# Query tiles of an input projection: three matmuls per step of 128 rows, or two, one of them over both parts of the weights

**Profile.** How to read it: one execution, slowest core, us unless ns; L and a number is a source line. 1 busy time by engine, 2 the same in 40 slices (tenths; PEclk the granted TensorE clock), 3 DMA queues, 4 the chain that set the end, 5 groups by cost and what they waited for, 6 DMA issues and landing times.

```text
span 602.2 us, 14335 instructions; the slowest of 8 cores (597.0 to 602.2 us)
## 1 busy us (share of the span) xinstructions
PE 556.6 (92%) x4434; PEld 541.1 (90%) x4434; DVE 430.1 (71%) x872; ACT 354.9 (59%) x778; POOL 241.7 (40%) x480
## 2 busy tenths in 40 slices
PE   2888999999998789799999899999999999999994
PEld 1888999999998678799998899999999999999994
DVE  3778574765747748888777583667799999996652
ACT  4687554555556627667666473646666666665540
POOL 3588785685856753741122004500122333220000
PEclk9999999999999969899999898999999999999998
DMA  8672121120111152322432373346466666667631
GB/s 231 211 190 65 29 75 49 43 65 29 32 50 28 33 205 71 106 82 95 163 106 87 72 237 100 115 137 215 135 193 203 207 203 195 200 193 225 205 113 56
DMA packets 25337, 76.00 MB, mean 126 GB/s; under 512 B 3632, under 2 KB 6704, under 8 KB 25136
## 3 DMA queue, kind: packets, MB, share of 16 engines
q1 hardware_dynamic: 25264, 75.09, 40.7%
HBM read 74.24 MB, written 0.84 MB: 125 GB/s over the span
## 4 chain that ended last, share of the span: by engine, by line
PE 58%; DVE 20%; issue 10%; POOL 6%; ACT 2%; DMA 1%; DVEq 1%; SPq 0%; POOLq 0%; ACTq 0%
PE bank L864 7%; DVE blk_lo L1526 7%; PE bank L808 6%; PE bank L809 6%; PE bank L810 6%; DVE conv L1725 4%; PE bank L781 4%; PE bank L783 3%; PE bank L782 3%; PE bank L865 3%; PE turned L927 3%; PE ps_o L954 3%; DVE up L1733 2%; DMA w_raw_first<-in_w_in_units 1%; POOL head_rstd L699 1%
## 5 line engine op out<-in xcount | busy, mean ns | idle before, releaser
L1526 DVE TENSOR_TENSOR blk_lo<-blk_raw,blk_hi 128x1024 fp32r<-128x1024 f32 (+1 forms) x104 | 125.7, 1211 | 16.6 <-ACT blk_hi L1200 16.2
L1200 ACT CAST blk_hi<-blk_raw 128x1024 fp32r<-128x1024 f32 (+1 forms) x108 | 110.3, 1023 | 21.1 <-PE bank L865 18.5
L808 PE MATMUL bank<-wkv_hi,xk_hi 128*128 128x256 f32 x320 | 94.8, 296 | 11.6 <-DVE xk_lo L1417 11.5
L810 PE MATMUL bank<-wkv_hi,xk_lo 128*128 128x256 f32 x320 | 92.0, 288 | 0.0
L809 PE MATMUL bank<-wkv_lo,xk_hi 128*128 128x256 f32 x320 | 92.0, 287 | 0.0
L808 PEld LDWEIGHTS bank<-wkv_hi,xk_hi 128*128 128x128 f32 x320 | 62.7, 196 | 12.9 <-issue 11.9
L770 POOL TENSOR_TENSOR gated<-conv 128x206 f32<-128x206 f32 x22 | 33.0, 1498 | 85.4 <-DVE conv L1727 73.5
L781 PE MATMUL bank<-h_hi,blk_hi 128*128 128x208 f32 x224 | 62.4, 278 | 1.6 <-DVE h_lo L1708 0.9
L809 PEld LDWEIGHTS bank<-wkv_lo,xk_hi 128*128 128x128 f32 x320 | 62.8, 196 | 0.7
L810 PEld LDWEIGHTS bank<-wkv_hi,xk_lo 128*128 128x128 f32 x320 | 62.7, 196 | 0.0
L783 PE MATMUL bank<-h_hi,blk_lo 128*128 128x208 f32 x224 | 62.5, 279 | 0.0
(11 more groups left out here) (260 smaller groups left out, 1849.1 us busy)
## 6 DMA issues: line engine op xcount, KB each, us to landing
blk_raw<-in_blocks SPq DMA_DIRECT2D x100, 512.0 KB, 4.1
w_raw<-in_w_in_units SPq DMA_DIRECT2D x20, 384.0 KB, 3.3
x_raw<-in_x_turned SPq DMA_DIRECT2D x8, 512.0 KB, 7.6
blk_raw<-in_blocks SPq DMA_DIRECT2D x8, 384.0 KB, 3.9
w_raw_first<-in_w_in_units SPq DMA_DIRECT2D x4, 384.0 KB, 7.2
x_raw<-in_mem_turned SPq DMA_DIRECT2D x2, 512.0 KB, 4.5
mem_raw<-in_mem_turned SPq DMA_DIRECT2D x1, 1024.0 KB, 4.8
xq_raw<-in_window_turned SPq DMA_DIRECT2D x1, 832.0 KB, 11.0
```

The source lines that it names most:

```text
L808: nc.tensor.matmul(out, x[0][:, k, :], w_hi[:, k, :], start=k == 0, stop=False)
L810: ins = nc.tensor.matmul(out, x[1][:, k, :], w_hi[:, k, :], start=False, stop=k == KT - 1)
L1200: nc.scalar.copy(blk_hi[:, b % RING, 0:k, :], blk_raw[:, b % RAWS, 0:k, :]).then_inc(blk_hi_done, 1)
L1526: nc.vector.tensor_tensor(blk_lo[:, b % RING, 0:k, :], blk_raw[:, b % RAWS, 0:k, :], f32(blk_hi[:, b % RING, 0:k, :]), ALU.subtract).then_ ...
```

**Timings so far.**

| what | value |
|---|---|
| time, median of 3 runs | 605.1 us (604.47 to 605.86) |
| time of the profiled execution | 603.73 us |
| its span, slowest core | 602.2 us |
| TensorE matmul busy | 556.6 us (92%) |
| TensorE weight load busy | 541.1 us (90%) |
| VectorE, ScalarE, GpSimd busy | 430.1, 354.9, 241.7 us (71, 59, 40%) |
| chain that ended last | TensorE 58%, VectorE 20%, issue 10%, GpSimd 6%, ScalarE 2% |

**Task.**

```python
h = _rmsnorm(x, norm_mix_g)
proj = jnp.einsum('bsd,de->bse', h, w_in)
dq, dk, dv, gq, gk, gv = jnp.split(proj, SPLITS, axis=-1)
```

**Change tried.** In units 0 to 4 a query tile takes two matmuls per step instead of three. The first has 256 moving columns, the high and the low part of the 128 weight columns side by side in one tile, and leaves two sums side by side in the bank; the second adds x_lo·w_hi to the second sum. ScalarE scales the first sum into `nat` as before; then VectorE scales the second and adds it. GpSimd, ScalarE and TensorE wait for that addition (`nat_added`) where they waited for ScalarE. The last unit still takes three matmuls per step and sum, but over all 384 columns at once, where it took three over 128 and three over 256; its weights lie in one tile, so the rounding of its weights is one operation of 384 columns for each step instead of two. The weight tiles lie at other addresses; which of them share space over time stays as it was, except that `raw_mem` moved with them.

```diff
-            kv = 1 if u == GQA_Q_UNIT else u % 2
-            return ((slice(0, P), wq_hi, wq_lo), (slice(P, UNIT_COLS), wkv_hi[kv], wkv_lo[kv]))
+            if u == GQA_Q_UNIT:
+                return ((slice(0, UNIT_COLS), w_last),)
+            return ((slice(0, P), wq), (slice(P, UNIT_COLS), wkv[u % 2]))
+
+        def both_sums(s):
+
+            return s[1] != GQA_Q_UNIT and s[2] in Q_TILES
...
+        def wait_natural(engine, n):
+
+            s = list(PROJ)[n]
+            if both_sums(s):
+                engine.wait_ge(nat_added, FROM_TWO[s] + 1)
+            else:
+                engine.wait_ge(nat_filled, FROM_ONE[s] + 1)
...
                 if n >= 2 and parts[0] == 0:
-                    pe.wait_ge(nat_filled, n - 1)
+                    wait_natural(pe, n - 2)
...
-                        out = ps[n % 2][0:r, col:col + width]
-                        nc.tensor.matmul(out, x[0][:, k, :], w_hi[:, k, :], start=k == 0, stop=False)
-                        nc.tensor.matmul(out, x[0][:, k, :], w_lo[:, k, :], start=False, stop=False)
-                        ins = nc.tensor.matmul(out, x[1][:, k, :], w_hi[:, k, :], start=False, stop=k == KT - 1)
-                    col += width
+                    if both_sums(("proj", u, t)):
+                        both = ps[n % 2][0:r, 0:2 * width].rearrange("p (s c) -> p s c", s=2)
+                        nc.tensor.matmul(both, x[0][:, k, :], w[:, :, k, :], start=k == 0, stop=False)
+                        ins = nc.tensor.matmul(ps[n % 2][0:r, width:2 * width], x[1][:, k, :], w[:, 0, k, :], start=False, stop=k == KT - 1)
+                    else:
+                        out = ps[n % 2][0:r, 0:width]
+                        nc.tensor.matmul(out, x[0][:, k, :], w[:, 0, k, :], start=k == 0, stop=False)
+                        nc.tensor.matmul(out, x[0][:, k, :], w[:, 1, k, :], start=False, stop=False)
+                        ins = nc.tensor.matmul(out, x[1][:, k, :], w[:, 0, k, :], start=False, stop=k == KT - 1)
...
+                elif kind == "proj" and both_sums((kind, *what)):
+                    u, t = what
+                    n, r, width = PROJ[kind, u, t], rows_of(t), P if t in Q_TILES else 2 * P
+                    dve.wait_ge(nat_first, FROM_TWO[kind, u, t] + 1)
+                    nc.vector.scalar_tensor_tensor(natural(u, t)[0:r, 0:width], ps[n % 2][0:r, width:2 * width], rstd[0:r, t:t + 1],
+                                                   natural(u, t)[0:r, 0:width], ALU.mult, ALU.add).then_inc(nat_added, 1)
```

More of the change, by code:

```diff
@@ L269, in numbered, with numbered_in @@
     return {s: n for n, s in enumerate([s for s in STEPS if s[0] in kinds])}
+def numbered_in(names):
+    return {s: n for n, s in enumerate(names)}
 PROJ = numbered("proj")
@@ L317, in build @@
         xq_hi, xq_lo = at("xq_hi", [P, KT, WIN], F32R, 64), at("xq_lo", [P, KT, WIN], F32R, 70.5)
-        wq_hi, wq_lo = at("wq_hi", [P, KT, P], F32R, 77), at("wq_lo", [P, KT, P], F32R, 81)
-        wkv_hi = [at(f"wkv_hi{s}", [P, KT, 2 * P], F32R, 85 + 16 * s) for s in range(2)]
-        wkv_lo = [at(f"wkv_lo{s}", [P, KT, 2 * P], F32R, 93 + 16 * s) for s in range(2)]
+        wq = at("wq", [P, 2, KT, P], F32R, 93)
+        wkv = [at(f"wkv{s}", [P, 2, KT, 2 * P], F32R, 77 + 24 * s) for s in range(2)]
+        w_last = at("w_last", [P, 2, KT, UNIT_COLS], F32R, 93)
         w_raw = at("w_raw", [P, 2, 2, UNIT_COLS], F32, 117)
@@ L345, in build @@
         blk_hi, blk_lo = at("blk_hi", [P, RING, KT, P], F32R, 0), at("blk_lo", [P, RING, KT, P], F32R, 16)
-        blk_raw = at("blk_raw", [P, RAWS, KT, P], F32, 85)
+        blk_raw = at("blk_raw", [P, RAWS, KT, P], F32, 77)
         mem_raw = at("mem_raw", [P, KT, N_MEM], F32, 56)
@@ L349, in build @@
         mk_hi, mk_lo = at("mk_hi", [P, KT, N_MEM], F32R, 32), at("mk_lo", [P, KT, N_MEM], F32R, 40)
-        raw_mem = at("raw_mem", [P, 2, N_MEM], F32, 77)
+        raw_mem = at("raw_mem", [P, 2, N_MEM], F32, 93)
         nat_sq = at("nat_sq", [P, UNIT_COLS], F32, 167.5)
@@ L429, in build @@
         mem_diag, mem_spread, mem_row_done = sem("mem_diag"), sem("mem_spread"), sem("mem_row_done")
-        proj_done, nat_filled = sem("proj_done"), sem("nat_filled")
+        proj_done, nat_filled, nat_first, nat_added = sem("proj_done"), sem("nat_filled"), sem("nat_first_sum"), sem("nat_added")
         head_squared, head_summed, head_mean, head_rstd_done, head_scaled, head_normed, roped, v_split = (
@@ L496, in w_slices @@
         def w_slices(u):
-            kv = 1 if u == GQA_Q_UNIT else u % 2
-            return ((slice(0, P), wq_hi, wq_lo), (slice(P, UNIT_COLS), wkv_hi[kv], wkv_lo[kv]))
+            if u == GQA_Q_UNIT:
[3 more added lines that the diff above has]
+            return s[1] != GQA_Q_UNIT and s[2] in Q_TILES
+        FROM_TWO = numbered_in([s for s in PROJ if both_sums(s)])
+        FROM_ONE = numbered_in([s for s in PROJ if not both_sums(s)])
+        def wait_natural(engine, n):
[4 more added lines that the diff above has]
+                engine.wait_ge(nat_filled, FROM_ONE[s] + 1)
         def mem_values(values, b):
@@ L628, in weight_hi @@
                 for j, k in enumerate((2 * i, 2 * i + 1)):
-                    for cols, hi, _ in w_slices(u):
-                        ins = nc.gpsimd.tensor_scalar(hi[:, k, :], src[:, j, cols], gain(G_MIX, k), 1.0, ALU.mult, ALU.mult)
+                    for cols, w in w_slices(u):
+                        ins = nc.gpsimd.tensor_scalar(w[:, 0, k, :], src[:, j, cols], gain(G_MIX, k), 1.0, ALU.mult, ALU.mult)
                 ins.then_inc(w_hi_done, 1)
@@ L706, in _ @@
                     if u in DIFF_UNITS:
-                        pool.wait_ge(nat_filled, n + 1)
+                        wait_natural(pool, n)
                     else:
@@ L799, in proj @@
                      for z in ((xq_hi, xq_lo) if t in Q_TILES else (xk_hi, xk_lo))]
[L800 to L806, removed]
-                        out = ps[n % 2][0:r, col:col + width]
-                        nc.tensor.matmul(out, x[0][:, k, :], w_hi[:, k, :], start=k == 0, stop=False)
-                        nc.tensor.matmul(out, x[0][:, k, :], w_lo[:, k, :], start=False, stop=False)
-                        ins = nc.tensor.matmul(out, x[1][:, k, :], w_hi[:, k, :], start=False, stop=k == KT - 1)
-                    col += width
+                cols, w = w_slices(u)[0 if t in Q_TILES else 1]
+                width = cols.stop - cols.start
+                for k in parts:
+                    if first and k % 2 == 0:
+                        pe.wait_ge(w_split, u * W_PIECES + k // 2 + 1)
+                    if both_sums(("proj", u, t)):
[7 more added lines that the diff above has]
+                        ins = nc.tensor.matmul(out, x[1][:, k, :], w[:, 0, k, :], start=False, stop=k == KT - 1)
                 if parts[-1] == KT - 1:
@@ L842, in mem_block @@
                     if b < 2:
-                        pe.wait_ge(nat_filled, n_proj - 1 + b)
+                        wait_natural(pe, n_proj - 2 + b)
                     if b >= 2:
@@ L1165, in weight_hi @@
                 for j, k in enumerate((2 * i, 2 * i + 1)):
-                    for cols, hi, _ in w_slices(u):
-                        ins = nc.scalar.activation(hi[:, k, :], src[:, j, cols], ACT.Copy, scale=gain(G_MIX, k))
+                    for cols, w in w_slices(u):
+                        ins = nc.scalar.activation(w[:, 0, k, :], src[:, j, cols], ACT.Copy, scale=gain(G_MIX, k))
                 ins.then_inc(w_hi_act, 1)
@@ L1225, in _ @@
                         act.wait_ge(v_split, sum(1 for s in [s for s in STEPS if s[0] == "proj"][:n - 2] if s[2] < NK))
-                    nc.scalar.activation(natural(u, t)[0:r, 0:width], ps[n % 2][0:r, 0:width], ACT.Copy, scale=rstd[0:r, t:t + 1]).then_inc(nat_filled, 1)
+                    nc.scalar.activation(natural(u, t)[0:r, 0:width], ps[n % 2][0:r, 0:width], ACT.Copy,
+                                         scale=rstd[0:r, t:t + 1]).then_inc(nat_first if both_sums(("proj", u, t)) else nat_filled, 1)
                 elif kind == "head_sums":
@@ L1231, in _ @@
                     g, heads = n - PROJ["proj", GQA_UNIT, Q_TILES[0]], 6 if u == GQA_Q_UNIT else 2
-                    act.wait_ge(nat_filled, n + 1)
+                    wait_natural(act, n)
                     if t < NK:
@@ L1406, in weight_low @@
                 for j, k in enumerate((2 * i, 2 * i + 1)):
-                    for cols, hi, lo in w_slices(u):
-                        ins = nc.vector.scalar_tensor_tensor(lo[:, k, :], src[:, j, cols], gain(G_MIX, k), f32(hi[:, k, :]), ALU.mult, ALU.subtract)
+                    for cols, w in w_slices(u):
+                        ins = nc.vector.scalar_tensor_tensor(w[:, 1, k, :], src[:, j, cols], gain(G_MIX, k), f32(w[:, 0, k, :]), ALU.mult, ALU.subtract)
                 ins.then_inc(w_split, 1)
```

**Forecast.** TensorE was taken to bound the units touched, busy 32.88 of 33 us; 4.0 us from units 1 to 4 and 1.3 from the last unit made 5.3 us less, 599.8 us, expected between 597.0 and 603.0.

**After the run.** The edit saved 0.66% of the run time.

The changed kernel took 600.11, 601.41 and 603.60 us against 605.1 us before: a ratio of 0.9934, with a 95% interval of 0.9912 to 0.9957, or 4.0 us less (605.1 x 0.0066). Two further executions, in which one die ran at a lower clock, are left out of the ratio.

The account below looks back on a forecast made before the run.

Parts of the forecast that it names:

- The cost of a step: Query tiles: two matmuls instead of three cost 0.12 + 0.11 against 0.33 us (large), 0.12 + 0.07 against 0.21 (small).
- Units 1 to 4: Query tiles on the path: about 0.8 us less on the large, 0.2 on the small, 1.0 per unit, 4.0 in all.
- Unit 0: First unit's query tiles: VectorE paces the splitting of x there, so no gain was counted.
- The addition: VectorE's ten additions in the query tiles: about 0.4 us each, in free time; the bank is wanted only a tile later.
- The last unit: First tile at half clock: 24 matmuls of 384 columns take 7.8 us, save 2.5, about half kept: 1.3 us.

**Why the prediction held in sum, and which steps were off.**

The time was forecast at 599.8 us, 5.3 us less; measured were 601.1 us, 4.0 us less. In what follows a unit is one of the six groups of 384 weight columns; its two query tiles have 128 rows (the large one) and 80 rows (the small one). The lead is by how much earlier than before the same instruction starts, as a mean over the eight cores.

The main cause of the outcome is that a step takes fewer matmuls, and so fewer weight loads. In units 1 to 4 it is the one that the forecast named: a narrow matmul is paced by loading the rows as weights, so that a step of two matmuls instead of three saves a whole load. This brought a lead of 3.4 us. With the wide matmul cut in two and all else as changed, the query tiles of units 1 to 4 were back at their old length to the hundredth of a microsecond, and the lead was 0.0 us. In the last unit 24 matmuls of 384 columns per tile instead of 48 of 128 and 256 brought another 3.2 us, part of it by a clock that rose earlier. Of these 6.6 us, 1.2 were lost in unit 4 and 1.4 behind the last unit.

That the sum came near is in part luck: the last unit gave 1.9 us more than its term, against 0.6 us that the lead of units 1 to 4 lacked and two losses that had no term (1.2 and 1.4 us).

**The cost of a step.** Forecast: 0.23 instead of 0.33 us on the large tile, 0.19 instead of 0.21 us on the small one. Measured from start to start: 0.23 and 0.19 us. The Trainium skill, TensorE: Matmul & The Clock Gate, section LDWEIGHTS (loading the stationary operand), gives the time of a load in ns as the number of its columns divided by 1.2; as an estimate from that figure, 107 ns for 128 columns and 67 ns for 80. The trace before agrees at the granted clock of 2.4 GHz: narrow matmuls followed each other every 0.11 us with 128 rows and every 0.07 us with 80. At 1.2 GHz it does not: in the last unit 24 narrow matmuls with 128 rows took 5.08 us, 0.21 us each.

**Units 1 to 4.** Forecast: 4.0 us. Measured from a unit's first query matmul to its first key matmul: 3.55 us less, 1.00 us in unit 1 and 0.84 to 0.86 in the others. Behind the large tile TensorE mixes the value rows with the probabilities of the unit before, and for this it needs their high and low parts, which VectorE splits. The tile has become shorter than that splitting. Timeline of TensorE behind the large tile of unit 2, before and then changed:

```profile
94.85 0.30 PE L897 MATMUL turned<-ident,nat 128*128 128x128 f32 x1
94.90 0.34 PE L954 MATMUL ps_o<-pt_hi,v_hi 128*128 128x208 f32 x1
```

```profile
93.58 0.29 PE L921 MATMUL turned<-ident,nat 128*128 128x128 f32 x1
93.89 0.34 PE L978 MATMUL ps_o<-pt_hi,v_hi 128*128 128x208 f32 x1
```

The mix (`ps_o`) followed 0.05 us behind the turn (`turned`), and now 0.31; VectorE's operation for the low part, 0.59 us long, begins at 93.15 and ends at 93.74 us. Over both query tiles of a unit this distance grew by 0.22 us in each of units 2 to 4 on this core, enough for the 0.15 us per unit that are missing. That the wait is all of them was read from the trace and not tested.

**Unit 0.** Forecast: nothing, as VectorE paces it. Measured: 0.2 us of lead at its last split of x.

**The addition.** Forecast: 0.4 us each, in time that VectorE has free. Measured: 0.35 us each, and with the additions kept and the matmul cut in two there was neither lead nor loss in front of unit 4's key tiles (0.0 us).

**The one tile for the last unit's weights.** The diff rounds the last unit's weights in operations of 384 columns instead of 128 and 256. The forecast gave this no term; it was the step that was left out. It cost 1.2 us in unit 4: beside VectorE's operations of 384 columns GpSimd's subtraction of 64 took up to 0.66 us, beside those of 128 and 256 up to 0.50, and GpSimd is a link of the chain that paces this unit. With VectorE's part alone put back to two operations the lead of 3.6 us lasted through unit 4, and the kernel took 0.9896 of the time before, where the change as made took 0.9934. The Trainium skill, SBUF — State Buffer, section Who interferes with whom, says that a VectorE instruction with two inputs in SBUF contends with a GpSimd instruction that reads SBUF. The lengths agree with that; which port is shared no run here shows.

**The last unit.** Forecast: a large tile of 7.8 us at the low clock, of whose 2.5 us half is kept, 1.3 us. Measured: 3.2 us, from a lead of 2.2 to one of 5.4. The direction was right and the size was not, for two reasons. The clock rose earlier, not at the same moment: the tile lay at 1.2 GHz for 4.2 us on average of the cores, against 7.1 us before, and from first start to last it took 5.5 to 6.7 us, 6.0 on average against 8.8. At the low clock a step took 0.96 us, 7.7 us for eight, as forecast. And the small tile, at 2.4 GHz, gave 0.4 us (from 4.45 to 4.05, first start to last), which the sum left out. The last unit's half of the change alone gave 2.2 us, with 2.8 us in that unit and the loss of 1.6 us in unit 4 in front of it.

**The end.** Forecast: no term. Of the 5.4 us of lead behind the last unit, 4.0 us are left at the end of the spans, although no part of the diff acts there. The lead is 5.5 us at 327 us, 4.7 at 539, and the last 0.7 us go behind that. Between 330 and 580 us the cores of both kernels fall to the low clock for some microseconds, at moments that differ from core to core. On the three cores where this lasted 3.4 to 6.8 us longer than before, the lead fell by 2.1 to 3.6 us between 327 and 539 us; on the two where it was shorter, the lead grew by 1.0 to 1.2; on the three where it was as long, it fell by 0.5 to 0.6. On the mean of the cores the low clock was only 0.4 us longer (2.6 against 2.1 us). So the clock goes with the spread between the cores, but accounts for little of the 1.4 us; what took the rest stays open, and why the clock falls was not tested.

**What to carry to other kernels.**

Where matmuls follow each other at a distance that goes with the loaded operand's columns and not with the moved ones, one load should move as much as the bank takes; a second sum and an addition on an engine with free time cost less than a third load. When operations are merged on VectorE, look at what GpSimd does beside them: wider operations, fewer of them, on an engine with room made small operations of a pacing engine twice as long (0.32 to 0.66 us). And compare the lead at named instructions, as a mean over the cores, beside the time: with the query tiles alone changed, the time went from 601.0 to 606.6 us between executions of one kernel, more than the terms that were in question.

**What the runs showed that was not expected.**

VectorE's width is felt on GpSimd: in the four kernels that were measured with the last unit's weights in one tile, the longest subtraction of 64 columns in unit 4 was 0.66 us on average of the cores in the three with low parts of 384 columns, and 0.45 us in the one with 128 and 256.

The low clock lasted longer in the tile with narrower matmuls. In the large tile of the last unit, TensorE was granted 1.2 GHz for 7.1 us (kernel before) and 8.8 us (query tiles alone changed) with 48 matmuls of 128 and 256 columns, and for 3.2 to 5.2 us in the four kernels with 24 matmuls of 384, in a mean over eight cores each. Single cores leave this pattern: one of the kernel before had the high clock through the whole tile. TensorE had stood idle just before that tile in all of them, for 2.3 to 2.8 us in the kernel before, 2.7 to 3.2 us in the changed one. With equal idle stretches of 2.3 to 2.8 us the low clock in the tile still lasted 8.8 us with the query tiles alone changed, and 3.2 us with 24 wide matmuls and the low part in two operations. What decides when the clock rises was not tested.
